# Expert blocks of 96 tokens in a mixture-of-experts layer: weights stationary and tokens moving in gate and up

### What does this kernel compute?

```python
def swiglu(h, w1, w3, w2):
    return (jax.nn.silu(h @ w1) * (h @ w3)) @ w2

def moe_swiglu(h, router, w1, w3, w2):
    logits = (h @ router).astype(jnp.float32)
    top_logit, top_idx = lax.top_k(logits, TOP_K)
    gate = jax.nn.softmax(top_logit, axis=-1)
    ...   # tokens sorted by expert into blocks of one expert each
    yb = lax.map(lambda args: swiglu(args[0], w1[args[1]], w3[args[1]], w2[args[1]]), (xb, block_expert))
    ...   # each row times its gate value, added to its token's row
```

### What does the change do?

Blocks hold 96 tokens (CAP), and up to five more can follow for experts with over 96 tokens, in three conditional groups. Gate and up take 128 columns of the weights as the stationary operand and move 96 tokens; the four quarters of a slice lie side by side in one bank, and h comes out transposed, so TensorE's transposes of h are gone. ScalarE and now GpSimd (before, VectorE) split it from `HE` in SBUF. The gather goes to banks 4 and 7 (before 0 and 1) and stands ahead of the down product of the last slice but one. The down product holds 96 tokens stationary. The routing tables are computed for the new capacity, and some semaphores are counted anew.

```diff
-OVER = 3
+CAP = 96
+OVER = 5
+OVER_GROUPS = [(0,), (1, 2), (3, 4)]
 NBLK = NE + OVER
+SC = JC * CAP
...
-            def gather(n, wait_banks):
+            def gather(n):
                 pe.wait_ge(p_ready, n + 1)
                 for b in (0, 1):
-                    if wait_banks:
-                        pe.wait_ge(G_free[b], n * G_USES[b])
                     for c in range(4):
-                        o = banks[b][:, c * P:(c + 1) * P]
+                        o = banks[(4, 7)[b]][:, c * CAP:(c + 1) * CAP]
...
                     for u in range(4):
                         wh, wl = unit_in((kind, s), u)
-                        i = split_products(banks[bank0 + b][:, :], False,
-                                           [(wh[:, k, :], wl[:, k, :], xg_hi[:, 2 * u + k, :], xg_lo[:, 2 * u + k, :])
-                                            for k in (0, 1)], u == 0, u == 3)
+                        for k in (0, 1):
+                            c = 2 * u + k
+                            for j in range(JC):
+                                o = banks[bank0 + b][:, j * CAP:(j + 1) * CAP]
+                                f = slice(j * P, (j + 1) * P)
+                                for p, (w, x) in enumerate(((wh, xg_hi), (wh, xg_lo), (wl, xg_hi))):
+                                    i = pe.matmul(o, w[:, k, f], x[:, c, :], start=(c, j, p) == (0, 0, 0),
+                                                  stop=c == DC - 1 and p == 2, skip_group_check=True)
                         i.then_inc(unit_done if u < 3 else fulls[b], 1)
-
-                def turn_h(s):
...
-                    c = slice(j * P, (j + 1) * P)
+                    c = slice(j * CAP, (j + 1) * CAP)
                     d = slice(half * 512, (half + 1) * 512)
-                    return split_products(banks[5 + half][:, :], False,
+                    return split_products(banks[5 + half][0:CAP, :], False,
...
-                    else:
-                        turn_h(s - 1)
                     up("w3", s)
+                    if s == NS - 1:
+                        pe.wait_ge(pT_ready, n + 1)
+                        gather(n + 1)
                     if s > 0:
                         down(s - 1)
-                turn_h(NS - 1)
-                gather(n + 1, True)
                 down_last()
...
                 def turn(s):
-                    act.wait_ge(heT_full, n * NS + s + 1)
+                    act.wait_ge(he_ready, n * NS + s + 1)
                     if s >= 2:
                         act.wait_ge(down_done, n * NS + s)
-                    act.copy(het_hi[:, s % 2, :], banks[4][:, :]).then_inc(het_hi_ready, 1)
+                    act.copy(het_hi[:, s % 2, :], HE[:, s % 2, :]).then_inc(het_hi_ready, 1)
...
-                        if kind == "w3" and u == 0 and s > 0:
+                        if kind == "w1" and u == 1 and s > 0:
                             turn(s - 1)
...
-            drain(dve.tensor_scalar(OV, gbank(task)[:, 2 * NE:3 * NE], float(P), None, ALU.is_gt), task)
+            dve.tensor_scalar(OV, gbank(task)[:, 2 * NE:3 * NE], float(CAP), None, ALU.is_gt)
+            drain(dve.tensor_scalar(TMPG, gbank(task)[:, 2 * NE:3 * NE], float(2 * CAP), None, ALU.is_gt), task)
...
-                    dve.tensor_tensor(HE[:, b, :], SGE[:, b, :], banks[2 + b][:, :], ALU.mult).then_inc(he_ready, 1)
+                    dve.tensor_tensor(HE[:, b, :], SGE[:, b, :], banks[2 + b][:, 0:SC], ALU.mult).then_inc(he_ready, 1)
...
+            def expert_block(n):
+                for s in range(NS):
+                    pool.wait_ge(het_hi_ready, n * NS + s + 1)
+                    pool.tensor_tensor(het_lo[:, s % 2, :], HE[:, s % 2, :], het_hi[:, s % 2, :].bitcast(F32),
+                                       ALU.subtract).then_inc(heT_ready, 1)
```

More of the change, by code:

```diff
@@ L198 @@
 COUNTED = 3 * len(EXPERT)
-G_USES = [5, 4]
-U_USES = [6, 5]
+USES = [NS - NS // 2, NS // 2]
 def build(nc, A, out):
@@ L257, in build @@
         act_lo = at("act_lo", W_TILES + FC * T, [P, FC, T], F32R)
-        xg_hi = at("xg_hi", W_X + DC * T, [P, DC, P], F32R)
-        xg_lo = at("xg_lo", W_X + DC * T + D, [P, DC, P], F32R)
+        xg_hi = at("xg_hi", W_X + DC * T, [P, DC, CAP], F32R)
+        xg_lo = at("xg_lo", W_X + DC * T + D, [P, DC, CAP], F32R)
         h_tok = at("h_tok", W_VTOK, [P, 2, D])
-        HE = at("expert_h", W_VTOK + 2 * D, [P, 2, SL])
+        HE = at("expert_h", W_VTOK + 2 * D, [P, 2, SC])
         u_tok = at("u_tok", W_X, [P, 2, D])
@@ L266, in build @@
         y_sb = at("expert_y", W_HT + D, [P, D])
-        SGE = at("expert_silu", W_END, [P, 2, SL])
-        het_hi = at("expert_hT_hi", W_END + 2 * SL, [P, 2, SL], F32R)
-        het_lo = at("expert_hT_lo", W_END + 4 * SL, [P, 2, SL], F32R)
+        SGE = at("expert_silu", W_END, [P, 2, SC])
+        het_hi = at("expert_hT_hi", W_END + 2 * SL, [P, 2, SC], F32R)
+        het_lo = at("expert_hT_lo", W_END + 4 * SL, [P, 2, SC], F32R)
         tabs = at("expert_tables", W_END + 6 * SL, [P, 8 * P + DC * NE])
@@ L312, in build @@
         HTOK, UTOK, UTR, NFW, FNW, YS, JUNK, OUTT = h_tok, u_tok, u_tokT, norm_w, norm_w, y_sb, junk, u_tok
-        PH, PG, PT = (tabs[:, 2 * i * P:2 * (i + 1) * P].rearrange("p (t s) -> p t s", t=2) for i in range(3))
+        PH, PG = (tabs[:, 2 * i * P:2 * i * P + 2 * CAP].rearrange("p (t s) -> p t s", t=2) for i in range(2))
+        PT = tabs[0:CAP, 4 * P:6 * P].rearrange("p (t s) -> p t s", t=2)
         IOTA = tabs[:, 6 * P:7 * P]
@@ L326, in build @@
         GATE2 = cols(84, 4).rearrange("p (t k) -> p t k", t=2)
-        RM = cols(88, 24).rearrange("p (t i) -> p t i", t=2)
-        GX = cols(112, 24).rearrange("p (t i) -> p t i", t=2)
-        CNT = cols(136, 8)
+        RM = cols(88, 28).rearrange("p (t i) -> p t i", t=2)
+        GX = cols(116, 28).rearrange("p (t i) -> p t i", t=2)
         OV = cols(144, 8)
@@ L332, in build @@
         TMP8 = cols(168, 16).rearrange("p (t e) -> p t e", t=2)
-        EID = cols(184, 4)
+        EID = cols(160, 6)
         ONE8 = cols(188, 8)
@@ L337, in build @@
         TMPG = cols(208, 8)
[L339 to L342, removed]
+        SEL, SELE, SELB, SHIFT = (y_sb[:, a:a + OVER * NE].rearrange("p (j e) -> p j e", j=OVER)
+                                  for a in (0, 40, 80, 120))
+        SELR, SELG = (y_sb[:, a:a + 2 * OVER * NE].rearrange("p (t j e) -> p t j e", t=2, j=OVER) for a in (160, 240))
+        OHG2 = y_sb[:, 320:320 + 4 * NE].rearrange("p (t k e) -> p t k e", t=2, k=2)
+        CUMX = y_sb[:, 352:360]
         banks = [ctx.enter_context(nc.psum_tensor(f"bank{i}", [P, 512], F32)) for i in range(8)]
@@ L411, in expert_unit_used @@
             elif kind == "w1":
-                eng.wait_ge(G_full[s % 2], n * G_USES[s % 2] + s // 2 + 2)
+                eng.wait_ge(G_full[s % 2], n * USES[s % 2] + s // 2 + 1)
             elif kind == "w3":
-                eng.wait_ge(U_full[s % 2], n * U_USES[s % 2] + s // 2 + 1)
+                eng.wait_ge(U_full[s % 2], n * USES[s % 2] + s // 2 + 1)
             else:
@@ L502, in build @@
         he_ready = sem("expert_h_ready")
-        heT_full = sem("expert_hT_full")
+        x_full = sem("gathered_full")
+        x_ready = sem("gathered_ready")
+        scatter_full = [sem(f"scatter_full{i}") for i in (0, 1)]
         heT_ready = sem("expert_hT_ready")
@@ L639, in _ @@
             block_load(NE - 1, NE - 1, eids[0])
-            for j in range(OVER):
-                with sp.If(over > j):
-                    block_load(eids[j], NE + j, eids[min(j + 1, OVER - 1)])
+            for group in OVER_GROUPS:
+                with sp.If(over > group[0]):
+                    for j in group:
+                        block_load(eids[j], NE + j, eids[min(j + 1, OVER - 1)])
             for t in (0, 1):
@@ L965, in gather @@
                                           start=t == 0, stop=t == 1)
-                    i.then_inc(G_full[b], 1)
+                    i.then_inc(x_full, 1)
             def expert_block(n):
@@ L976, in up @@
                     bank0, fulls = (0, G_full) if kind == "w1" else (2, U_full)
-                    if kind == "w1":
-                        pe.wait_ge(G_free[b], n * G_USES[b] + s // 2 + 1)
+                    if kind == "w1" and s >= 2:
+                        pe.wait_ge(G_free[b], n * USES[b] + s // 2)
+                    elif kind == "w1":
+                        pe.wait_ge(x_ready, 2 * n + 2)
                     elif s >= 2:
@@ L984, in up @@
                         wh, wl = unit_in((kind, s), u)
-                        i = split_products(banks[bank0 + b][:, :], False,
-                                           [(wh[:, k, :], wl[:, k, :], xg_hi[:, 2 * u + k, :], xg_lo[:, 2 * u + k, :])
-                                            for k in (0, 1)], u == 0, u == 3)
-                        i.then_inc(unit_done if u < 3 else fulls[b], 1)
-                def turn_h(s):
[L991 to L996, removed]
+                        for k in (0, 1):
```

(117 more changed lines are left out.)

### Where does the old version spend its time?

One profiled execution on the slowest core, in us unless ns is written; L12 is line 12 of the kernel. 1 busy time (PEld: TensorE's weight loads), 2 busy tenths in 40 slices (PEclk: granted clock), 3 DMA queues, 4 the chain that ended last, 5 costly groups with the idle time before them and its releaser, 6 DMA issues.

```text
span 1649.7 us, 24731 instructions
## 1 busy us (share of the span) xinstructions
PE 1566.5 (95%) x8697; PEld 1351.9 (82%) x8697; DVE 1273.2 (77%) x1531; ACT 1083.7 (66%) x1394; POOL 71.6 (4%) x51
## 2 busy tenths in 40 slices
PE   6699899999999888999999999999999999999995
PEld 5688789999888877888888888888888888888884
DVE  4379655554457747998998998998998998998995
ACT  3356544443447546887787787887887887787884
POOL 0004200000002500000000000000000000000000
PEclk9799999999999988999999999999999999999998
DMA  6522134455342178998998998998998998998960
GB/s 198 191 103 103 52 134 173 133 199 171 136 154 103 52 262 304 377 366 318 373 369 313 364 382 313 365 380 313 370 370 317 362 390 306 369 376 312 376 229 29
DMA packets 189228, 433.43 MB, mean 263 GB/s; under 512 B 6827, under 2 KB 9080, under 8 KB 189156
## 3 DMA queue, kind: packets, MB, share of 16 engines
q1 hardware_dynamic: 187456, 429.48, 71.6%
q0 software_dynamic: 1232, 2.60, 0.8%
q10 hardware_dynamic: 468, 0.40, 0.1%
HBM read 430.58 MB, written 1.87 MB: 262 GB/s over the span
## 4 chain that ended last, share of the span: by engine, by line
PE 88%; DVE 4%; DMA 3%; ACT 2%; issue 1%; DVEq 0%; ACTq 0%; POOL 0%; SPq 0%
PE bank L691 79%; DMA ring<-in_w_in_dram 3%; PE bank L964 2%; PE bank L995 1%; PE bank L1045 1%; PE bank L802 1%; PE bank L774 1%; DVE w_lo L436 1%; PE bank L680 0%; DVE tiles L1540 0%; PE bank L940 0%; PE bank L749 0%; PE bank L866 0%; ACT tiles L1187 0%; PE bank L761 0%
## 5 line engine op out<-in xcount | busy, mean ns | idle before, releaser
L1700 DVE TENSOR_TENSOR w_lo<-ring,w_hi 128x1024 fp32r<-128x1024 f32 x675 | 810.3, 1222 | 86.9 <-ACT w_hi L1339 58.8
L1339 ACT CAST w_hi<-ring 128x1024 fp32r<-128x1024 f32 x675 | 709.0, 1055 | 172.6 <-PE bank L691 171.9
L691 PE MATMUL bank<-w_hi,xg_hi 128*128 128x512 f32 x896 | 357.1, 399 | 1.6 <-DVE xg_lo L1733 1.6
L691 PE MATMUL bank<-w_lo,xg_hi 128*128 128x512 f32 x896 | 349.6, 390 | 0.0
L691 PE MATMUL bank<-w_hi,xg_lo 128*128 128x512 f32 x896 | 348.7, 389 | 0.0
L436 DVE TENSOR_TENSOR w_lo<-ring,w_hi 128x1024 fp32r<-128x1024 f32 x138 | 175.4, 1272 | 154.9 <-ACT w_hi L429 154.8
L691 PE MATMUL bank<-x_hi,w_hi 128*128 128x272 f32 x864 | 258.9, 300 | 30.7 <-DVE w_lo L436 15.9
L691 PE MATMUL bank<-x_hi,w_lo 128*128 128x272 f32 x864 | 253.6, 294 | 0.0
L691 PE MATMUL bank<-x_lo,w_hi 128*128 128x272 f32 x864 | 253.2, 293 | 0.0
L691 PEld LDWEIGHTS bank<-w_hi,xg_hi 128*128 128x128 f32 x896 | 168.3, 188 | 36.2 <-issue 3.4
L691 PEld LDWEIGHTS bank<-w_lo,xg_hi 128*128 128x128 f32 x896 | 168.2, 188 | 35.9
(11 more groups left out here) (235 smaller groups left out, 1413.7 us busy)
## 6 DMA issues: line engine op xcount, KB each, us to landing
ring<-in_moe_w_dram SPq DMA_DIRECT2D x338, 1024.0 KB, 7.1
ring<-in_w_in_dram SPq DMA_DIRECT2D x14, 2048.0 KB, 8.0
ring<-in_dense_w_dram SPq DMA_DIRECT2D x14, 2048.0 KB, 7.8
ring<-in_w_out_dram SPq DMA_DIRECT2D x4, 2048.0 KB, 7.8
ring<-in_dense_w_dram SPq DMA_DIRECT2D x2, 1536.0 KB, 7.8
ring<-in_dense_w_dram SPq DMA_DIRECT2D x2, 1024.0 KB, 5.3
tiles<-in_x_dram SPq DMA_DIRECT2D x1, 1024.0 KB, 5.6
out_dram<-u_tok SPq DMA_DIRECT2D x2, 512.0 KB, 3.8
```

The source lines that it names most:

```text
L691: i = pe.matmul(out, *((w, x) if w_first else (x, w)), start=start and k == 0 and p == 0, stop=stop and k == len(pairs) - 1 and p == 2)
L1339: act.copy(WH[:, (len(UNITS) + m) % NW, :], src).then_inc(hi_ready, 1)
L1700: dve.tensor_tensor(WL[:, i, :], src, WH[:, i, :].bitcast(F32), ALU.subtract).then_inc(lo_ready, 1)
```

### What were the times without the change?

| what | value |
| --- | --- |
| time, median of 3 runs | 1650.89 us (1649.02 to 1650.94) |
| span of the profiled execution | 1649.7 us |
| TensorE matmul busy | 1566.5 us (95%), 8697 matmuls |
| TensorE weight load busy | 1351.9 us (82%) |
| VectorE busy | 1273.2 us (77%) |
| ScalarE busy | 1083.7 us (66%) |
| GpSimd busy | 71.6 us (4%) |
| issues of expert weights | 338 of 1024 KB |
| share of TensorE's matmuls in the chain that ended last | 88% |

### Faster or slower?

Run time went up by 96.7%.

The changed kernel takes 3245.86 us, median of 4 runs (3243.75 to 3251.38), against 1650.24 us before: a ratio of 1.967, 95% interval 1.965 to 1.970. The forecast was 2200 us, with 2850 us as the upper end of its range.

The account below looks back on a forecast made before the run. TensorE was taken to bound the kernel: gate and up grow 71.4 us a block, less 3.1 us for transposes, so a block grows by 68 us; 1651 + 8 x 68 = 2195 us, predicted as 2200 us, range 1690 to 2850 us.

Parts of the forecast that it names:

- TensorE bounds the kernel, so its spacing decides: In expert blocks the chain of waits stays on TensorE's matmuls; VectorE and the transfers leave some 5% only.
- The spacing of 110 ns, from the weight load: Gate and up: each 96-column matmul was taken to cost 110 ns, set by its own weight load.
- The clock: Gate and up: the router's 207 ns at clock 0.50 became 104 ns at full clock; 110 ns was then used throughout.
- The term of 147.8 us for gate and up: Per expert block: 1344 matmuls at 0.110 us each, 71.4 us more than the 76.4 us before.
- the rest of the block: Expert block outside gate and up: only seven transposes of h go, 3.1 us; other moves are worth under 1 us.
- The rival of a slower rate for short rows: Gate and up: rounded type loses its rate in short rows, 167 ns for 96 columns; 2810 us, no separate chance.
- The rival of a ninth block for an expert with more than 96 tokens: Expert blocks: an expert over 96 tokens adds a ninth block, about 193 us; no separate chance given.
- The rival of spacing by columns, 1610 us: Gate and up: 53 ns a matmul, 71.7 us, block near 120 us; faster by over 0.2% had chance 0.12.
- GpSimd's split of h hides: Expert blocks: splitting h on GpSimd was to hide beneath TensorE's longer gate and up, adding no time.
- The router row's own 207 ns: Profile row for plain float32 matmuls of 8 columns, 6.64/32 us at clock 0.50; the prediction took it for the weight load.

### Why was the prediction right in direction and wrong in size?

**The main cause.** With the weights stationary, gate and up are 1344 short matmuls in a block, each with a weight load of its own that takes longer than the 96 tokens that move; and with so few columns moving under each load TensorE's granted clock fell to 0.50 for most of the time. So four in five of the loads are paid for at 1.2 GHz, 213 ns a matmul, where the others take 111 ns at 2.4 GHz. A block went from 125 to 325 us, times eight. That the load sets the spacing is shown by two runs: 48 tokens moved in place of 96 left it at 213 ns (3302.6 us in all), and 64 columns of weights held in place of 128 cut it from the full clock's 111 to 58 ns (1687.9 us). The second also halves the rows that a matmul writes, which no run parts from the load. That the few columns cost the clock is shown by a third: with 256 columns moved by as many matmuls the granted clock went from 0.60 to 0.99 and the time from 3245.9 down to 2346.4 us.

**What each part is worth.** The 256-column run holds the clock, with a spacing of 119 ns; at 111 ns it would take 2346 - 8 x 1344 x 0.008 = 2260 us. By this estimate the load, with all else that the change brought, costs 2260 - 1650 = 610 us, and the lost clock 3246 - 2260 = 986 us.

**TensorE bounds the kernel, so its spacing decides: right.** VectorE fell from 77% to 39% busy, while TensorE's matmuls were busy 97% of the span. The chain of waits after does not show it by itself, as 78% of it has no releaser named.

**The spacing of 110 ns, from the weight load: right at full clock.** It was taken from the router's matmuls with 8 columns, 207 ns at the clock of 0.50, halved for full clock; measured were 111 ns at 1.0 and 213 ns at 0.50. The Trainium skill, "TensorE: Matmul & The Clock Gate", section "LDWEIGHTS (loading the stationary operand)", puts a load at its columns divided by 1.2, in ns; by this estimate it is 107 ns for 128 columns and 53 ns for 64. The trace agrees nearly at the full clock, with 111 and 58 ns between starts; at half clock it shows 213 ns for 128 columns.

**The clock: this is the step that failed.** The prediction halved the router's 207 ns "at full clock" and multiplied 1344 by 0.110, taking without a word that the full clock of the old gate and up would stay. A warning lay in that row: its loads, with hardly any columns moving, had run at 0.50. It was no proof, for the clock had fallen just before it, after TensorE had stood idle for 2.6 us (0.59 from 608 to 611 us, 0.50 from 611 to 612 us); but it did not come back during the 6.6 us of these matmuls either. The term of 147.8 us for gate and up measured 260 us in two blocks that were summed, not far from the 1344 x 0.213 = 286 us of the half clock throughout, since the full clock is there only for the first microseconds after a down product: in one gate product the clock, back since 1407.4 us, fell at 1417.5, some 6.5 us after the short matmuls began. The low clock also reached into the rest of the block, a term that the prediction kept at its old size less the transposes, 125 - 76.4 - 3.1 = 45 us: it measured 62 to 63 us in the same two blocks, for a matmul of the down product takes 0.43 us at 0.50 and 0.23 us at 1.0. Not all of this is the clock: with 256 columns moved, at the full clock, it still was 51 to 52 us. Blocks grew by 200 us, not by 68. The same page of the Trainium skill says in "What's actually happening" that "the default state is throttled, and activity releases the throttle". The trace agrees in part: the clock rose within down products. But it also shows the granted clock at 0.50 with matmuls recorded in 32.00 of 32.00 us, so a busy record did not keep the full clock here.

**The rival of a slower rate for short rows: fell.** The prediction gave it 2810 us. It needed 167 ns for 96 columns at full clock; measured were 111 ns. At 0.50 the spacing is the same at 48, 96 and 128 columns, so there is no rate per column to be seen. Its time came nearer to the measured one than the forecast, for a wrong reason, and still below it.

**The rival of a ninth block for an expert with more than 96 tokens: did not come about.** The weights still take 338 transfers, and each of the three products of gate and up (high x high, high x low, low x high) has 8 x 448 matmuls.

**The rival of spacing by columns, 1610 us: fell.** It needed 53 ns; measured were 111 ns at full clock, and even with the load halved 58 ns, where the kernel took 1687.9 us.

**GpSimd's split of h hides: right but for a trifle.** TensorE waited 15.6 us for it in all, some 2 us in a block.

**The range.** It ended at 2850 us, since neither case had the load and the half clock together. The router row's own 207 ns, not halved, would have given 1344 x 0.207 = 278.2 us and 1651 + 8 x (278.2 - 76.4 - 3.1) = 3241 us. That this is so close to 3246 us is in part luck: gate and up took 18 us less than that in a block, as a fifth of their matmuls ran at the full clock, and the rest of the block took 17 us more.

### What carries over to other kernels?

Before turning a product around, compare two numbers for the short side: the columns moved and the weight load, here about 110 ns at full clock, only a little less than the 119 ns that 256 columns took. Below that, fewer columns saved nothing, and they cost the clock: blocks of 96 tokens took 712 us more than blocks of 128 in the same orientation. A spacing read at one level of the granted clock is priced at both levels, and the clock of the new stream is a term of the sum. Where the old profile has a stretch with as few columns beside its loads, its granted clock is the first hint; a pause before it can be the cause as well.

### What did the hardware show that was not expected?

- The granted clock fell to 0.50 with TensorE's matmuls busy in 32.00 of 32.00 us. In the stretches from 900 to 1500 us it was 0.58 on average with 48 columns under each load of 128, 0.60 with 96, 0.85 with 128 and 0.99 with 256. With 96 columns under a load of 64 it was 0.99.
- Under a load of 128 columns the spacing is 111 ns at one level of the clock and 213 ns at the other, so the load follows TensorE's clock and is no fixed time.
- Short rows of the rounded type keep their rate: 96 columns fit into 58 ns under the half load and 256 into 119 ns, and a matmul stayed one record at 48, 96, 128 and 256 columns.
- The share of time in which weight loads are busy warned of nothing: 82% before, where they hid beneath 512 columns, and 91% after, where they bound.
